# A decoder layer with retrieval over 16,384 experts: top keys a step later over four score banks, and a gate spread shared by VectorE and GpSimd

## Chip, cores and metric

The kernel runs on one core of a Trainium2 chip. The metric is the device time of one execution in microseconds (us). Engines are named TensorE (PE; its weight loads PEld), VectorE (DVE), ScalarE (ACT), GpSimd (POOL) and SyncE (SP, which only issues DMAs here).

## What is computed

For 1024 tokens of width 1024, one layer: a token-mixing sublayer (one input projection, an RG-LRU branch and a gated MLP branch, merge, output projection, layer norm), then product-key retrieval over 128 x 128 experts and a second layer norm. The retrieval is what the change touches:

```
q = (x @ wq).reshape(t, 8 heads, 2, 128)
scores = einsum('thpd,hpnd->thpn', q, sub_keys)            # 128 keys per half head
s1, i1 = top_k(scores[:, :, 0], 16);  s2, i2 = top_k(scores[:, :, 1], 16)
top_s, pos = top_k(all 256 sums s1 + s2, 16);  idx = i1 * 128 + i2 at pos
gate = softmax(top_s)
h = einsum('thkd,td->thk', u_tab[idx], x)
out = einsum('thk,thkd->td', gelu(h) * gate, v_tab[idx])
```

All data are float32.

## The kernel before

The tokens go through the mixing sublayer in two halves of 512 (four blocks of 128 each). The retrieval has two forms. The first six blocks are *sparse*: for each head, the 16 chosen rows of U and V are gathered from memory for every token. The last two blocks (256 tokens) are *dense*: their gates are spread into a full 16,384 x 256 matrix, and all of U and V passes through TensorE in 128 tiles.

**The sparse loop** sets the order of everything. It runs over 96 half-heads H (16 for each block), eight rows (slots s) each. In each H:
- GpSimd gathers the U rows of H, then the V rows of H-1, 512 KB a slot (`gather_u`, `gather_v`); each waits until its ring slot is free.
- VectorE takes eight dot products (`dot`), forms `weights(H-1)`, does the phase of H (other work placed by hand), then its own share of the sum over V rows (`combine`), and at even H the choice of the next head's experts (`select`).
- ScalarE does the gelu of the dots, makes diagonal matrices of the weights (`diagonals(H-1)`), evacuates a finished block (`evacuate`, at H 16, 32, 48, 64), then its phase.
- TensorE does its phase, then adds each remaining slot, `diag @ v_row`, into two PSUM banks (`combine`, L1066). `by_vector(H)` says how many slots VectorE takes: 2 in H 18 to 31 and 34 to 47, all 8 from H 72, else none.

**The phases** put the second half's work beside the loop: projections and mixing from H 10 to 47 (`a1`, `a2_step`, `a3`), then queries, scores and top keys of 16 tiles in H 48 to 59 (`a4`, `A4_LATER`). In step t TensorE projects tile t and makes the scores of tile t-1 (L1046), ScalarE copies the query of tile t-1, and VectorE does `top_keys` of tile t-2, all in the same H. The scores go through two banks. `pick` (`PICKS`) combines top keys into experts and gates for the dense blocks.

**The spread** (H 67 to 72, `SPREADS`) makes the dense gate matrix in 32 groups q of eight tokens. For each token it needs two matrices of one-hot rows: `left` (one-hot of the first key, times the gate) and `right` (one-hot of the second key); one matmul of them for each token (`spread`, L1089) gives its 128 x 128 gates. VectorE makes `left` (L1518, L1521); ScalarE makes `right` as relu(1 - (count - key)^2) (L743, L746) and copies the result to `stage` (`spread_out`, L756). Both are double buffered. TensorE does the group of slot s right behind its combine of slot s of the half-head before. SyncE writes `stage` to memory in eight parts of 2 MB.

**The dense tiles** (from H 73) run beside the rest of the sparse loop. TensorE does U of tile i, then V of tile i-3 (`AHEAD` = 3; L1100, L1109). Between them ScalarE takes a gelu (`tile_gelu`) and VectorE multiplies by the gates read back from memory (`tile_gates`, L1532), each at fixed places in its loop. SyncE's queue asks, in this order, for U of tile i (once U of tile i-4 is used), every fourth tile for the gates of four tiles, and for V of tile i (once V of tile i-4 is used). U, V and the gate tiles have four, four and two buffers.

Of the kernel before, what the change touches and what calls it, by code (L numbers as in the profile page):

```python
# [37 lines left out]
ALU = mybir.AluOpType  # L38
# [7 lines left out]
P = 128  # L46
# [56 lines left out]
PICKS = {51: (0,), 53: (1,), 55: (2,), 57: (3,), 59: (4,), 60: (5, 6), 61: (7, 8), 62: (9, 10),  # L103
         63: (11, 12), 64: (13, 14), 65: (15,)}
# [64 lines left out]
def build(nc, x, x_t, w_mix, w_gb, w_v, w_out, w_q, ws_t, bs, chan_d, ln_d, peer_u, peer_v, u_t,  # L169
          x1_d, g_d, out):  # L170
    with ExitStack() as ctx:
# [44 lines left out]
        h_last = sb("h_last", [P, CT])  # L216
        gg, rr, ii = (sb(n, [P, HALF]) for n in ("gg", "rr", "ii"))
# [41 lines left out]
        left = [over_w(f"left{i}", [P, SPREAD, P], D * i) for i in range(2)]  # L259
        right = [over_w(f"right{i}", [P, SPREAD, P], D * (2 + i)) for i in range(2)]  # L260
# [3 lines left out]
        stage = [over_late(f"stage{i}", [P, NKEY, STAGE], NKEY * STAGE * i) for i in range(2)]  # L264
        dv = [over_late(f"dv{i}", [P, D], D * i) for i in range(4)]
        da = [t[:, i * DT:(i + 1) * DT] for t in (gg, rr) for i in range(2)]
        dgt = [t[:, :].rearrange("p (k a t) -> p k a t", k=NSTAGE, a=4) for t in (x1_next, x1_now)]
# [54 lines left out]
        left_ready, right_ready, spread_mm, spread_ev = (  # L322
            sem(n) for n in ("left_ready", "right_ready", "spread_mm", "spread_ev"))
# [19 lines left out]
        def first_block_of(h, t):  # L343

            return 1 if h == 0 and tile_of(h, t) < 2 else 0

# [23 lines left out]
        def _(eng):  # L370
# [96 lines left out]

            for k in range(NSTAGE):
                eng.wait_ge(spread_ev, (k + 1) * STAGE // SPREAD)
                eng.dma_start(g_d[k], stage[k % 2][:, :, :]).then_inc(g_written[k % 2], 16)  # L470
            eng.wait_ge(spread_mm, NSPREAD)
            for i in range(NKEY):
                if i >= 4:
                    eng.wait_ge(du_mm, i - 3)
                eng.dma_start(du[i % 4][:, :, :].rearrange("p k n -> p (k n)"), u_t[i]).then_inc(du_in[i % 4], 16)
                if i == 0:
                    for k in range(2):
                        eng.wait_ge(g_written[k], 16 * NSTAGE // 2)
                    eng.wait_ge(seeded, BPH)
                    eng.wait_ge(u_used, BPH * HEADS * TOPK)  # L480
                if i % 4 == 0:
                    if i >= 8:
                        eng.wait_ge(da_ready, i - 4)
                    eng.dma_start(dgt[i // 4 % 2].rearrange("p k a t -> p k (a t)"),
                                  g_d[:, :, i:i + 4, :].rearrange("k p a t -> p k (a t)")
                                  ).then_inc(dgt_in[i // 4 % 2], 16)
# [68 lines left out]
        def _(eng):  # L555
# [129 lines left out]
            def a4(h, step):  # L685
                t = step - 1
                if 0 <= t < QT:
                    eng.wait_ge(q_mm, QT * h + t + 1)
                    eng.wait_ge(sc_ev, QT * h + t + 1)
# [47 lines left out]
            def spread_right(q):  # L737

                if q >= 2:
                    eng.wait_ge(spread_mm, q - 1)  # L740
                blk, t = divmod(q * SPREAD, P)
                for k in range(SPREAD):
                    eng.activation(right[q % 2][:, k, :], count[:, :], ACT.Square, scale=-1.0,  # L743
                                   bias=by_pick[:, blk, 1, t + k:t + k + 1])
                eng.drain()  # L745
                eng.activation(right[q % 2][:, :, :], right[q % 2][:, :, :], ACT.Relu, scale=-1.0, bias=ones[:, :]  # L746
                               ).then_inc(right_ready, 1)

            def spread_out(q):

                k, t = divmod(q * SPREAD, STAGE)
                if t == 0 and k >= 2:
# [3 lines left out]
                eng.activation(stage[k % 2][:, :, t:t + SPREAD].rearrange("p a t -> p t a"),  # L756
                               ps[:, bank:bank + 2, :].rearrange("p b (t a) -> p (b t) a", a=NKEY),
# [33 lines left out]
            def phase(H):  # L791
# [26 lines left out]
                for q in SPREADS.get(H, ()):  # L818
                    spread_right(q)
# [5 lines left out]
            for H in range(NH):  # L825
# [30 lines left out]
        def _(eng):  # L856
# [174 lines left out]
            def a4(h, step):  # L1031
# [8 lines left out]
                if 0 <= t < QT:  # L1040
                    eng.wait_ge(q_ev, QT * h + t + 3)
                    eng.wait_ge(sc_ev, QT * h + t + 1)
                    if h == 0 and t == 0:
                        eng.wait_ge(ids_ready, 1)
                    for b in range(first_block_of(h, t), BPH):
                        mm = eng.matmul(ps[:, SC_BANK + t % 2, b * P:(b + 1) * P],  # L1046
# [33 lines left out]
            def spread(q):  # L1080
# [6 lines left out]
                eng.wait_ge(right_ready, q + 1)  # L1087
# [80 lines left out]
        def _(eng):  # L1168
# [97 lines left out]
            def top_keys(h, t):  # L1266
# [6 lines left out]
                best_keys([ps[:, SC_BANK + t % 2, b * P:(b + 1) * P] for b in blocks],  # L1273
# [236 lines left out]
            def spread_left(q):  # L1510
# [3 lines left out]
                if q >= 2:  # L1514
# [4 lines left out]
                                  count[:, :].unsqueeze(1).to_broadcast(cube), ALU.is_equal)  # L1519
                eng.drain()  # L1520
                eng.tensor_tensor(left[q % 2][:, :, :], left[q % 2][:, :, :],  # L1521
                                  by_pick[:, blk, 2, t:t + SPREAD].unsqueeze(2).to_broadcast(cube), ALU.mult
                                  ).then_inc(left_ready, 1)

            def tile_gates(i):

                if i >= 4:
# [3 lines left out]
                by_stage = lambda t: t.rearrange("p (k t) -> p k t", k=NSTAGE)  # L1531
                eng.tensor_tensor(by_stage(da[i % 4]), by_stage(dg[i % 4][:, :]), dgt[i // 4 % 2][:, :, i % 4, :],  # L1532
                                  ALU.mult).then_inc(da_ready, 1)
# [104 lines left out]
            def phase(H):  # L1638
# [13 lines left out]
                for t in A4_LATER.get(H, ()):  # L1652
                    a4(1, t)
# [103 lines left out]
```

## Time and profile before

| | |
|---|---|
| median of 3 runs | 3485.68 us (3475.15 to 3489.3) |
| profiled execution | 3481.64 us, span 3479.4 us |
| TensorE busy | 2977.7 us (86%), granted clock 0.935 |
| VectorE busy | 2264.4 us (65%) |
| GpSimd busy | 1765.5 us (51%) |
| ScalarE busy | 886.6 us (25%) |
| DMA | 1079.44 MB, mean 310 GB/s |

The busy shares are means over stages that differ: the first 373 us have no gathers, the sparse loop follows with the phases beside it, and the dense tiles fill the last 1100 us. What a change of one stage is worth has to be read in that stage. The granted clock is TensorE's, as a share of its full speed.

### The profile page before, as it was taken

To read this page: it belongs to the slowest core of one execution; us is meant where nothing else is said; L and a number is where in the kernel's file an instruction comes from. 1 tells how busy PE (TensorE), PEld (TensorE's weight loads), DVE (VectorE), ACT (ScalarE), POOL (GpSimd) and SP (SyncE) were. 2 spreads that over 40 slices of the span, in tenths; PEclk is the share of its full clock that TensorE was granted. 3 is DMA by queue.
4 is the path that set the end of the run, shared out by engine and by line. 5 is a ranking of instruction groups with operands and counts; after the bars stand their busy time and mean duration, and the time that the engine had idled before them with its cause. 6 is when DMAs were issued, how large, how long until landed. Compare 5 with 4: busy or idle time off the path is not lost.

```text
span 3479.4 us, 32347 instructions
## 1 busy us (share of the span) xinstructions
PE 2977.7 (86%) x8994; PEld 1677.8 (48%) x8994; DVE 2264.4 (65%) x4801; ACT 886.6 (25%) x1663; POOL 1765.5 (51%) x1595
## 2 busy tenths in 40 slices
PE   8999799999999899778778577777988898888897
PEld 7887444444444344334333233444555555555554
DVE  5555777666787668786677798674555555544555
ACT  4763121223333233121111115981000000100000
POOL 0000577777777777777456676444333343323431
PEclk9999899999999999988989789989999999999998
DMA  5222799999999999999777799779988888888885
GB/s 191 95 97 92 293 348 386 399 367 372 373 389 378 360 359 374 396 382 378 272 265 273 284 330 350 288 283 352 335 318 314 333 328 306 304 306 325 314 321 180
DMA packets 320097, 1079.44 MB, mean 310 GB/s; under 512 B 32320, under 2 KB 65088, under 8 KB 318912
## 3 DMA queue, kind: packets, MB, share of 16 engines
q0 software_dynamic: 221184, 805.40, 61.7%
q1 hardware_dynamic: 97456, 267.46, 20.9%
q10 hardware_dynamic: 1296, 4.72, 0.3%
q8 instruction: 66, 1.08, 0.1%
q14 instruction: 95, 0.78, 0.1%
HBM read 1052.29 MB, written 25.17 MB: 310 GB/s over the span
## 4 chain that ended last, share of the span: by engine, by line
PE 55%; DVE 15%; DMA 15%; issue 5%; ACT 3%; POOL 3%; DVEq 2%; ACTq 1%; SPq 0%; POOLq 0%
PE ps L1066 15%; DMA du<-u_t_dram 12%; PE ps L1100 10%; PE ps L1109 9%; PE ps L862 8%; PE ps L871 6%; DVE u_area L1538 6%; PE ps L965 3%; DMA v_rows<-peer_v_dram,id_now 2%; POOL v_rows L528 2%; ACT right L743 1%; PE ps L886 1%; DMA u_area<-peer_u_dram,id_now 1%; POOL u_area L518 1%; ACTq L745 1%
## 5 line engine op out<-in xcount | busy, mean ns | idle before, releaser
L528 POOL DMA_INDIRECT v_rows<-peer_v_dram,id_now x768 | 904.9, 1178 | 815.0 <-DVE acc L1563 438.4
L1066 PE MATMUL ps<-v_rows,diag 128*128 128x512 f32 x2080 | 967.7, 622 | 242.8 <-ACT diag L710 184.7
L518 POOL DMA_INDIRECT u_area<-peer_u_dram,id_now x768 | 831.8, 1083 | 307.2 <-issue 208.5
L1066 PEld LDWEIGHTS ps<-v_rows,diag 128*128 128x128 f32 x2080 | 408.3, 200 | 758.4 <-issue 517.0
L1538 DVE CUSTOM_DVE_ANT_0 u_area<-u_area,x_now 128x1024 f32<-128x1024 f32 x512 | 603.6, 1223 | 91.1 <-DMA u_area<-peer_u_dram,id_now 84.0
L1100 PE MATMUL ps<-v_area,du 128*128 128x256 f32 x2048 | 508.4, 405 | 162.3 <-DMA du<-u_t_dram 161.9
L1100 PEld LDWEIGHTS ps<-v_area,du 128*128 128x128 f32 x2048 | 410.7, 204 | 303.6 <-DMA du<-u_t_dram 214.6
L1563 DVE SCALAR_TENSOR_TENSOR acc<-v_rows,wact,acc 128x1024 f32<-128x1024 f32 x245 | 314.6, 1284 | 23.3 <-issue 1.6
L1538 DVE CUSTOM_DVE_ANT_0 u_area<-u_area,x_area 128x1024 f32<-128x1024 f32 x256 | 306.5, 1220 | 8.0 <-DMA u_area<-peer_u_dram,id_now 2.9
L536 POOL CAST id_now<-ids 128x16 uint32<-128x16 uint16 x48 | 26.5, 552 | 534.0 <-DVE ids L1475 533.9
L862 PE MATMUL ps<-x_area,w_area 128*128 128x512 f32 x640 | 279.9, 592 | 0.0
L764 ACT ACTIVATE dg<-ps 128x256 f32<-128x256 f32 x128 | 49.2, 384 | 839.4 <-PE ps L1100 839.1
L700 ACT ACTIVATE hact<-hdot 128x8 f32<-128x8 f32 x96 | 20.0, 209 | 921.8 <-DVE hdot L1538 921.8
L1109 PE MATMUL ps<-dv,rr 128*128 128x512 f32 x512 | 230.0, 592 | 0.0
L1109 PE MATMUL ps<-dv,gg 128*128 128x512 f32 x512 | 230.0, 592 | 0.0
L862 PE MATMUL ps<-v_area,w_area 128*128 128x512 f32 (+1 forms) x512 | 223.5, 590 | 0.7 <-ACT v_area L673 0.7
L862 PEld LDWEIGHTS ps<-x_area,w_area 128*128 128x128 f32 x640 | 121.0, 190 | 149.2 <-issue 149.2
L710 ACT ACTIVATE diag<-ident,wact 128x128 f32<-128x128 f32 x520 | 159.9, 388 | 4.2 <-PE ps L1066 0.7
L862 PEld LDWEIGHTS ps<-v_area,w_area 128*128 128x128 f32 x512 | 97.2, 192 | 116.7 <-issue 111.9
L1109 PEld LDWEIGHTS ps<-dv,rr 128*128 128x128 f32 x512 | 97.3, 190 | 96.0 <-issue 92.8
L1109 PEld LDWEIGHTS ps<-dv,gg 128*128 128x128 f32 x512 | 97.3, 190 | 95.6 <-issue 92.3
L1532 DVE TENSOR_TENSOR gg<-dg,x_next 128x256 f32<-128x256 f32 x32 | 13.6, 425 | 179.5 <-DMA x_next<-gate_scratch 97.8
(215 smaller groups left out, 3118.4 us busy)
## 6 DMA issues: line engine op xcount, KB each, us to landing
du<-u_t_dram SPq DMA_DIRECT2D x128, 512.0 KB, 7.4
dv<-peer_v_dram SPq DMA_DIRECT2D x128, 512.0 KB, 5.9
w_area<-w_mix_dram SPq DMA_DIRECT2D x64, 512.0 KB, 6.6
w_area<-w_q_dram SPq DMA_DIRECT2D x32, 576.0 KB, 7.0
gate_scratch<-stage SPq DMA_DIRECT2D x8, 2048.0 KB, 10.3
u_area<-peer_u_dram,id_now POOLq DMA_INDIRECT x768, 7.8
v_rows<-peer_v_dram,id_now POOLq DMA_INDIRECT x768, 7.3
w_area<-w_gb_dram SPq DMA_DIRECT2D x16, 640.0 KB, 5.8
```

The costliest lines, as they stand in the source:

```text
L518: eng.indirect_dma_start(u_ring[s], None, peer_u, bass.IndirectOffsetOnAxis(ap=id_now[:, H // 2 % 2, k:k + 1], axis=0)).then_inc(u_in[s], 16)
L528: eng.indirect_dma_start(v_ring[s], None, peer_v, bass.IndirectOffsetOnAxis(ap=id_now[:, H // 2 % 2, k:k + 1], axis=0)).then_inc(v_in[s], 16)
L710: eng.activation(diag[:, s, :], ident[:, :], ACT.Copy, scale=wact[:, H % 2, s:s + 1]).then_inc(diag_ready, 1)
L764: eng.activation(dg[i % 4][:, :], ps[:, TILE_BANKS[i % 4], 0:DT], ACT.Gelu_apprx_tanh).then_inc(dg_ready, 1)
L862: mm = eng.matmul(ps[:, bank, lo:], w[:, k, :], rhs[:, k, lo:], start=(k == 0), stop=(k == KT - 1))
L871: mm = eng.matmul(ps[:, bank, :], w_parts[j][a][:, k * P:(k + 1) * P], x_parts[b][:, k, :], start=(k == 0 and a + b == 0), stop=(k == KT - ...
L965: mm = eng.matmul(ps[:, bank, :], lhs(k, b), wrow(k), start=(k == 0), stop=(k == KT - 1))
L1066: mm = eng.matmul(ps[:, j, :], diag[:, s, :], v_ring[s][:, j * HALF:(j + 1) * HALF], start=False, stop=False, skip_group_check=True)
L1100: mm = eng.matmul(ps[:, TILE_BANKS[i % 4], 0:DT], du[i % 4][:, k, :], x1t[:, k, HALF - DT:], start=(k == 0), stop=(k == KT - 1))
L1109: mm = eng.matmul(ps[:, 2 + 2 * blk + j, :], da[i % 4][:, blk * P:(blk + 1) * P], dv[i % 4][:, j * HALF:(j + 1) * HALF], start=False, stop ...
L1538: eng.tensor_tensor_reduce(u_ring[s], u_ring[s], x1_of(block_of(H)), 1.0, 0.0, ALU.mult, ALU.add, hdot[:, H % 2, s:s + 1]).then_inc(u_used, 1)
L1563: eng.scalar_tensor_tensor(out=acc[:, :], in0=v_ring[s], scalar=w, in1=acc[:, :], op0=ALU.mult, op1=ALU.add).then_inc(combined, 1)
```

## The change

- `top_keys` of the second half is taken from its place in `a4` and done one H after ScalarE's copy step (`TOPK_LATER`); the second half's scores go through four banks (`sc_bank`), and the waits of TensorE and ScalarE on them are loosened to match. `PICKS` is shifted.
- `by_vector` gives VectorE one slot of eight in H 2 to 15 and three (it was two) in H 18 to 31 and 34 to 47.
- In ScalarE's loop the phase stands ahead of `evacuate` and `load_next`.
- In the spread VectorE makes both one-hots, and GpSimd multiplies the gates on (`spread_gates`), placed between its gathers. `left` moves to another area.
- The stage and the scratch in memory hold runs of four keys; `tile_gates` reads with a step of four elements.
- SyncE asks for the first four U tiles after the first part of the gates is written, and for U of tile i+4 behind the requests of tile i, once U of tile i is used. Two waits ahead of the first tiles (`seeded`, `u_used`) go.

```
+TOPK_LATER = {H + 1: [t - 1 for t in steps if 0 <= t - 1 < QT] for H, steps in A4_LATER.items()}
-PICKS = {51: (0,), 53: (1,), 55: (2,), 57: (3,), 59: (4,), 60: (5, 6), 61: (7, 8), 62: (9, 10),
-         63: (11, 12), 64: (13, 14), 65: (15,)}
+PICKS = {52: (0,), 54: (1,), 56: (2,), 58: (3,), 60: (4, 5), 61: (6, 7), 62: (8, 9), 63: (10, 11),
+         64: (12, 13), 65: (14, 15)}
...
-    return 2 if 18 <= H < 48 and H % 16 >= 2 else 0
+    if H % 16 < 2 or H >= 48:
+        return 0
+    return 1 if H < 16 else 3
...
+            return SC_BANK + t % (4 if h else 2)
...
+                if k == 0:
+                    eng.wait_ge(sc_mm, 2 * QT)
+                    for i in range(4):
+                        tile_u(i)
...
             for i in range(NKEY):
-                if i >= 4:
-                    eng.wait_ge(du_mm, i - 3)
-                eng.dma_start(du[i % 4][:, :, :].rearrange("p k n -> p (k n)"), u_t[i]).then_inc(du_in[i % 4], 16)
...
+                if i + 4 < NKEY:
+                    eng.wait_ge(du_mm, i + 1)
+                    tile_u(i + 4)
...
+            def spread_gates(q):
+
+                wait_alone(eng, left_hot, q + 1)
+                blk, t = divmod(q * SPREAD, P)
+                eng.tensor_tensor(left[q % 2][:, :, :], left[q % 2][:, :, :],
+                                  by_pick[:, blk, 2, t:t + SPREAD].unsqueeze(2).to_broadcast([P, SPREAD, P]), ALU.mult
+                                  ).then_inc(left_ready, 1)
...
                     for s in range(RING):
                         gather_u(H, s)
+                    beside = SPREADS.get(H, ())
+                    for q in beside[:2]:
+                        spread_gates(q)
                     if H:
                         for s in range(RING):
                             gather_v(H - 1, s)
+                            if s + 2 < len(beside):
+                                spread_gates(beside[s + 2])
...
-            def spread_right(q):
...
                 gelu(H)
                 if H:
                     diagonals(H - 1)
+                phase(H)
                 if p == 0 and 0 < b <= 4:
                     evacuate(b - 1)
                     if b + 1 < BPH:
                         load_next(b + 1)
-                phase(H)
...
-                                  count[:, :].unsqueeze(1).to_broadcast(cube), ALU.is_equal)
-                eng.drain()
-                eng.tensor_tensor(left[q % 2][:, :, :], left[q % 2][:, :, :],
-                                  by_pick[:, blk, 2, t:t + SPREAD].unsqueeze(2).to_broadcast(cube), ALU.mult
-                                  ).then_inc(left_ready, 1)
+                                  count[:, :].unsqueeze(1).to_broadcast(cube), ALU.is_equal).then_inc(left_hot, 1)
+                eng.tensor_tensor(right[q % 2][:, :, :], by_pick[:, blk, 1, t:t + SPREAD].unsqueeze(2).to_broadcast(cube),
+                                  count[:, :].unsqueeze(1).to_broadcast(cube), ALU.is_equal
+                                  ).then_inc(right_ready[q % 2], 1)
```

## Rows read from the trace of the kernel before

**Rows 1.** Stretches by stage: from:to, length, busy us (instructions) by engine, TensorE clock, DMA.

```profile
core 0: us, PE busy (x) PEld busy (x) DVE busy (x) ACT busy (x) POOL busy (x), PEclk, DMA share, GB/s
372.90:623.80 250.90, 243.38 (x651) 115.82 (x650) 198.06 (x729) 48.55 (x116) 174.61 (x157) 0.98 0.97 369
818.90:1574.70 755.80, 687.12 (x1633) 305.49 (x1632) 563.96 (x1032) 221.30 (x412) 566.94 (x494) 0.96 0.98 376
1574.70:1964.80 390.10, 304.29 (x767) 141.23 (x767) 265.67 (x916) 59.04 (x144) 230.11 (x205) 0.88 0.79 289
1964.80:2127.50 162.70, 114.35 (x230) 48.08 (x229) 146.43 (x361) 30.99 (x77) 124.92 (x108) 0.84 0.93 335
2127.50:2350.20 222.70, 157.76 (x703) 99.13 (x702) 156.86 (x230) 192.23 (x386) 109.35 (x101) 0.91 0.82 300
2381.60:3462.30 1080.70, 935.94 (x3064) 602.78 (x3064) 579.20 (x908) 84.17 (x183) 392.01 (x369) 0.94 0.84 312
```

**Rows 2.** Waits between 1574.7 and 1964.8: us in total, times, longest.

```profile
DVE top_v L1252 <- PE ps L1046: 102.1, 10, 16.8
```

**Rows 3.** Timeline of VectorE, H 50: start, length, instruction, idle time before.

```profile
1660.78 0.89 DVE L1252 MAX8 top_v<-ps 128x8 f32<-128x128 f32 x4 [16.14 <-PE ps L1046]
...
1666.23 0.42 DVE L1441 TENSOR_TENSOR cand<-top_v 128x256 f32<-128x256 f32 x1
...
1672.05 0.17 DVE L1475 SCALAR_TENSOR_TENSOR ids<-picked 128x16 uint16<-128x16 f32 x1
```

**Rows 4.** Timeline of TensorE after it.

```profile
1682.14 15.74 PE L1066 MATMUL ps<-v_rows,diag 128*128 128x512 f32 x32 [13.63 <-ACT diag L710]
```

**Rows 5.** Chain that ended last, 520 to 600: start, length, what.

```profile
522.84 13.74 PE ps L1066 x32
536.58 6.87 PE ps L862 x16
543.44 0.89 PE ps L1046 x8
```

**Rows 6.** Timeline of VectorE at H 32.

```profile
1194.56 0.55 DVE L1205 TENSOR_SCALAR xc<-xa,chan 128x512 f32<-128x512 f32 x1 [17.50 <-ACT xa L627]
```

**Rows 7.** Instructions by group, 2100 to 2360: busy us, mean ns, idle before.

```profile
L743 ACT ACTIVATE right<-count,by_pick 128x128 f32<-128x128 f32 x256 | 77.1, 386 | 0.0
...
L756 ACT ACTIVATE stage<-ps 128x1024 f32<-128x1024 f32 x32 | 62.4, 1950 | 0.3 <-PE ps L1089 0.3
...
L1518 DVE TENSOR_TENSOR left<-by_pick,count 128x1024 f32<-128x1024 f32 x32 | 39.1, 1223 | 57.5 <-PE ps L1089 56.9
L746 ACT ACTIVATE right<-right,ones 128x1024 f32<-128x1024 f32 x32 | 36.7, 1148 | 2.2
```

**Rows 8.** Timeline of TensorE in the spread; clock 0.5 from 2214.7 to 2225.0.

```profile
2216.35 3.78 PE L1066 MATMUL ps<-v_rows,diag 128*128 128x512 f32 x4 [4.57 <-ACT diag L710]
2222.04 3.43 PE L1089 MATMUL ps<-left,right 128*128 128x128 f32 x16 [1.91 <-ACT right L746]
```

**Rows 9.** V gathers, 2127.5 to 2350.2, from issue to landing.

```profile
DMA to landing us min/median/max: 4.0/6.1/11.3
```

**Rows 10.** Timelines: GpSimd's cast alone, and beside a dot of VectorE.

```profile
1612.46 0.21 POOL L536 CAST id_now<-ids 128x16 uint32<-128x16 uint16 x1
...
1672.14 1.22 DVE L1538 CUSTOM_DVE_ANT_0 u_area<-u_area,x_now 128x1024 f32<-128x1024 f32 x1
1672.39 1.02 POOL L536 CAST id_now<-ids 128x16 uint32<-128x16 uint16 x1 [16.17 <-DVE ids L1475]
```

**Rows 11.** GpSimd's instructions by group.

```profile
L508 POOL TENSOR_SCALAR_AFFINE_SELECT ws<-ws 128x1024 f32<-128x1024 f32 x1 | 1.1, 1092 | 21.0 <-DMA ln_gb<-ln_dram 21.0
```

**Rows 12.** Waits between 2381.6 and 3462.3.

```profile
PE ps L1100 <- DMA du<-u_t_dram: 155.5, 59, 11.2
...
DVE gg L1532 <- DMA x_next<-gate_scratch: 71.2, 7, 13.5
```

**Rows 13.** DMA issues, 2350 to 3479: count, size, median us to landing.

```profile
du<-u_t_dram SPq DMA_DIRECT2D x128, 512.0 KB, 7.4
...
x_next<-gate_scratch SPq DMA_DIRECT2D x16, 512.0 KB, 15.0
```

More of the change, by code:

```diff
@@ L216, in build @@
         h_last = sb("h_last", [P, CT])
+        gates_at = -(-nc.sbuf_base // 32) * 32
         gg, rr, ii = (sb(n, [P, HALF]) for n in ("gg", "rr", "ii"))
@@ L257, in over_late @@
             return nc.alloc_sbuf_tensor_at(name, shape, F32, offset=late_at + 4 * at)
-        left = [over_w(f"left{i}", [P, SPREAD, P], D * i) for i in range(2)]
-        right = [over_w(f"right{i}", [P, SPREAD, P], D * (2 + i)) for i in range(2)]
+        left = [t[:, :].rearrange("p (t n) -> p t n", n=P) for t in (x1_next, x1_now)]
+        right = [nc.alloc_sbuf_tensor_at("right0", [P, SPREAD, P], F32, offset=gates_at),
+                 over_w("right1", [P, SPREAD, P], 4 * D)]
         by_pick = over_w("by_pick", [P, DB, 3, P], 5 * D)
@@ L263, in build @@
         dg = [over_w(f"dg{i}", [P, DT], 4 * D + DT * i) for i in range(4)]
-        stage = [over_late(f"stage{i}", [P, NKEY, STAGE], NKEY * STAGE * i) for i in range(2)]
+        stage = [over_late(f"stage{i}", [P, NKEY // 4, STAGE, 4], NKEY * STAGE * i) for i in range(2)]
         dv = [over_late(f"dv{i}", [P, D], D * i) for i in range(4)]
         da = [t[:, i * DT:(i + 1) * DT] for t in (gg, rr) for i in range(2)]
-        dgt = [t[:, :].rearrange("p (k a t) -> p k a t", k=NSTAGE, a=4) for t in (x1_next, x1_now)]
+        dgt = [t[:, :].rearrange("p (t a) -> p t a", a=4) for t in (x1_next, x1_now)]
         dx = [over_w(f"dx{i}", [P, D], D * i) for i in range(DB)]
@@ L321, in build @@
             sem(n) for n in ("picked_all", "pick_exp", "pick_gate", "pick_t", "pick_ev"))
-        left_ready, right_ready, spread_mm, spread_ev = (
-            sem(n) for n in ("left_ready", "right_ready", "spread_mm", "spread_ev"))
+        left_hot, left_ready, spread_mm, spread_ev = (sem(n) for n in ("left_hot", "left_ready", "spread_mm", "spread_ev"))
+        right_ready = [sem(f"right_ready{i}") for i in range(2)]
         g_written = [sem(f"g_written{i}") for i in range(2)]
@@ L345, in first_block_of, with sc_bank @@
             return 1 if h == 0 and tile_of(h, t) < 2 else 0
+        def sc_bank(h, t):
+            return SC_BANK + t % (4 if h else 2)
         def x1_of(b):
@@ L466, in _, with tile_u @@
                             "a p n -> (a p) n")).then_inc(w_in[j], 16)
+            def tile_u(i):
+                eng.dma_start(du[i % 4][:, :, :].rearrange("p k n -> p (k n)"), u_t[i]).then_inc(du_in[i % 4], 16)
             for k in range(NSTAGE):
                 eng.wait_ge(spread_ev, (k + 1) * STAGE // SPREAD)
-                eng.dma_start(g_d[k], stage[k % 2][:, :, :]).then_inc(g_written[k % 2], 16)
-            eng.wait_ge(spread_mm, NSPREAD)
-            for i in range(NKEY):
-                if i >= 4:
-                    eng.wait_ge(du_mm, i - 3)
-                eng.dma_start(du[i % 4][:, :, :].rearrange("p k n -> p (k n)"), u_t[i]).then_inc(du_in[i % 4], 16)
[L476 to L480, printed above, removed]
+                eng.dma_start(g_d[k], stage[k % 2][:, :, :, :].rearrange("p g t a -> p (g t a)")
+                              ).then_inc(g_written[k % 2], 16)
+                if k == 0:
+                    eng.wait_ge(sc_mm, 2 * QT)
+                    for i in range(4):
+                        tile_u(i)
+            for k in range(2):
+                eng.wait_ge(g_written[k], 16 * NSTAGE // 2)
+            for i in range(NKEY):
                 if i % 4 == 0:
[L482 to L485, printed above, removed]
+                    eng.wait_ge(*((da_ready, i - 4) if i >= 8 else (spread_mm, NSPREAD)))
+                    eng.dma_start(dgt[i // 4 % 2].rearrange("p (k t) a -> p k (t a)", k=NSTAGE),
+                                  g_d[:, :, i * STAGE:(i + 4) * STAGE].rearrange("k p n -> p k n")
                                   ).then_inc(dgt_in[i // 4 % 2], 16)
@@ L688, in a4 @@
                     eng.wait_ge(q_mm, QT * h + t + 1)
-                    eng.wait_ge(sc_ev, QT * h + t + 1)
+                    if h and t >= 2:
+                        eng.wait_ge(sc_mm, QT * h + t - 1)
+                    elif not h:
+                        eng.wait_ge(sc_ev, QT * h + t + 1)
                     lo = first_block_of(h, t) * P
@@ L735, in dense_std @@
                 eng.activation(rstd2[:, :], rstd2[:, :], ACT.Sqrt).then_inc(dfin_std, 1)
-            def spread_right(q):
[L739 to L744, printed above, removed]
-                eng.drain()
-                eng.activation(right[q % 2][:, :, :], right[q % 2][:, :, :], ACT.Relu, scale=-1.0, bias=ones[:, :]
-                               ).then_inc(right_ready, 1)
             def spread_out(q):
@@ L755, in spread_out @@
                 bank = 2 + 2 * (q % 3)
-                eng.activation(stage[k % 2][:, :, t:t + SPREAD].rearrange("p a t -> p t a"),
-                               ps[:, bank:bank + 2, :].rearrange("p b (t a) -> p (b t) a", a=NKEY),
+                eng.activation(stage[k % 2][:, :, t:t + SPREAD, :].rearrange("p g t a -> p t g a"),
+                               ps[:, bank:bank + 2, :].rearrange("p b (t g a) -> p (b t) g a", g=NKEY // 4, a=4),
                                ACT.Copy).then_inc(spread_ev, 1)
@@ L1041, in a4 @@
                     eng.wait_ge(q_ev, QT * h + t + 3)
-                    eng.wait_ge(sc_ev, QT * h + t + 1)
+                    eng.wait_ge(sc_ev, QT * h + t + (-1 if h else 1))
                     if h == 0 and t == 0:
@@ L1086, in spread @@
                 eng.wait_ge(left_ready, q + 1)
-                eng.wait_ge(right_ready, q + 1)
+                eng.wait_ge(right_ready[q % 2], q // 2 + 1)
                 for k in range(SPREAD):
@@ L1272, in top_keys @@
                 eng.wait_ge(sc_mm, QT * h + t + 1)
-                best_keys([ps[:, SC_BANK + t % 2, b * P:(b + 1) * P] for b in blocks],
+                best_keys([ps[:, sc_bank(h, t), b * P:(b + 1) * P] for b in blocks],
                           [top_v[:, g, half_key, :] for g in pair_no],
@@ L1651, in phase @@
                     a3(1, H - A3_AT)
-                for t in A4_LATER.get(H, ()):
-                    a4(1, t)
+                for t in TOPK_LATER.get(H, ()):
+                    top_keys(1, t)
                 for n in PICKS.get(H, ()):
```

10 lines of the change are left out of this document (3 added, 7 removed).

## The prediction, on record before the result

> **What bounds the kernel now.** I cut the span at the half-heads (the loop index H, eight gathered U rows and eight V rows each) and took the table of stretches first [rows 1]: no engine bounds the whole, so each stage is read by itself. In the two long stretches before 1574.7 us TensorE is busy 97 and 91% of the time while the DMA share is 0.97 and 0.98 at 369 and 376 GB/s, so two limits lie on each other. From 1574.7 to 1964.8 (second half's query projections and top keys, H 48 to 59) both ease off, 304 of 390 us and 289 GB/s: something waits. From 2127.5 to 2350.2 (the gate spread, H 67 to 72) ScalarE is the busiest, 192 of 223 us. From 2381.6 to 3462.3 (the dense tiles) TensorE is busy 936 of 1081.
>
> The waits say who is late. In H 48 to 59 VectorE waits 102 us for the scores of L1046 [rows 2]. The timeline shows a ring: VectorE's second top keys of an even half-head sit 16.14 us until TensorE, busy with a half-head's combine, gives scores [rows 3]; then select, then the next dots; meanwhile TensorE idles 13.63 us for the next diagonals [rows 4]. In the dense stage TensorE waits 155.5 us for U tiles [rows 12], which land 7.4 us (median) after the request [rows 13]; the request goes out one TensorE tile ahead.
>
> **The change, part by part.** The sum is made against the profiled execution, 3481.6 us (span 3479.4, some 2 us outside it); the median of the runs shown, 3485.7, is 4 above. About 0.5% (17 us) is what timings of this kernel can tell from none.
>
> *Combine slots.* VectorE takes one slot of eight in H 2 to 15 (14 slots) and a third in 18 to 31 and 34 to 47 (28). Each takes 13.74/8 = 1.72 us off TensorE [rows 5], 72 in all, one diagonal off ScalarE (not its limit there), and puts an accumulate of about 1.28 us, 54 in all, on VectorE, busy 79 and 75% [rows 1]. But DMA stands at 0.97 and 0.98, and a V gather into that slot now waits in POOL's queue for VectorE's accumulate, which follows its phase, with seven gathers behind it. I take -15; bounds -60 (most of the TensorE time) and +30 (each slot costs VectorE's excess, exposed).
>
> *ScalarE's order.* Its phase goes ahead of the evacuation of a finished block. At H 32 VectorE waits 17.50 us for a copy stuck behind it [rows 6]; some 13 us come back, as the evacuation's two copies then delay only the seed. The reload of the next block, issued after it, has a whole block of cover; uncovered it would cost a landing, about 6. -13, bounds -14 and 0.
>
> *Later top keys, four banks.* The same 16 top-key steps move up to a half-head later, so their scores exist. Over H 50 to 59 (342 us) TensorE has 10 combines of 13.74 plus 14 projections of 6.87 and 15 score sets of 0.89 [rows 5], 247 us; the stretch from 372.9 has the same mix at 97% busy [rows 1], so with some landings late about 260. VectorE has about 230. Gain 80, bounds 60 and 92. What is late next is TensorE. The picks move too: one more falls in H 60 to 65, where VectorE is the limit (146 of 163 us [rows 1]): +5, a pick being a select of some 6 us [rows 3] without its last step.
>
> *One-hots and gates.* VectorE still makes two operations of 1.22 us for each group of eight tokens. ScalarE loses eight squares and a relu, 4.2 us a group [rows 7]. The multiply goes to POOL, and its place decides: POOL gathers U of H, multiplies groups q0 and q1, gathers V slot 0 of H-1, multiplies q2, gathers slot 1, multiplies q3, and so on. The multiply of q2 waits for VectorE's one-hot, which waits for the spread of q0 (double buffer); that spread stands behind TensorE's combine of slot 0, which waits for the gather of slot 0, issued just before. So a loop closes through one full DMA landing for each group from q2 on, and V gathers that ran a half-head ahead no longer do. One turn:
> - gather from issue to landing: 4.0 fastest, 6.1 median in this stretch, where eight are in flight [rows 9]; alone, but beside the 2 MB gate writes, I take 5.0.
> - TensorE combine and spread: after an idle 4.57 us they took 3.78 and 3.43 at the granted clock of 0.5 (1.2 GHz) [rows 8], 6.9 overlapped; the loop leaves it idle longer than that. With the clock back for the spread 5.5.
> - one-hot of q+2: 1.22. Then the other one-hot, also two inputs from SBUF, starts at once.
> - POOL's multiply. A cast of 16 elements took 0.21 us while VectorE ran nothing and 1.02 where it started beside a dot, ending 0.05 us after that dot [rows 10]: POOL stands behind such an operation. So another 1.22. The Trainium skill says the same, that a VectorE instruction with two SBUF inputs blocks a GpSimd one that reads SBUF (SBUF — State Buffer, Who interferes with whom); the trace agrees, and without this rule each turn would be 1.2 shorter, the stage 24.
> - the multiply itself is in no row. The nearest, one input over 128x1024, took 1.09 [rows 11]; with two inputs I take twice that, 2.2, bounds 1.1 and 4.4. The Trainium skill gives 4497 ns for 2048 elements (GPSIMD Engine Reference, Performance versus the Vector engine), an estimate of about 2.25 here; no run here shows it yet.
> - hand-overs between engines, an estimate: 0.5.
> Together 17.0. There are four such turns in H 67 to 70, three in 71, one in 72: 20, 340 us. Around them each half-head has four V and eight U gathers at 1.25 (109 us in 101 instructions [rows 1] is 1.08, plus a short pause), 15.0, the last landing (6.0), a dot (1.2) and two serial groups (2 x 4.64): 31.5, six times 189. The stage takes 529 instead of 223: +306. Bounds: turn 13.6 and outside 29.3 gives +225; turn 20 and outside 35 gives +387. Runs of four shorten ScalarE's 1.95 us copy at best to the relu's 1.15, beside an idle ScalarE: nothing.
>
> *U tiles.* Four are requested during the spread, so TensorE doesn't wait for the first ones (up to 11.2 us each [rows 12]) at the stage's start; the gate tiles still must be written and read back. -17, bounds -30 and 0. In the loop a tile is asked for with three tiles ahead, some 25 us, against landings of 7.4 [rows 13]. Removed: 155.5 us of waiting and some 20 of slow clock (granted 0.94 [rows 1]). Three quarters of it, -125: the stretch's 312 GB/s become 353, near the 376 that went with share 0.98. The price on SP's queue: a gate tile stands behind a U request and is asked for 4 us later; its landing already is 15.0 [rows 13] and VectorE waits for it. VectorE's gate reads become strided; it is idle 502 of 1081 us [rows 1], and its waits for ScalarE would take a doubling. Bounds -165 and 0.
>
> **Sum.** -15 -13 -80 +5 +306 -17 -125 = +61: 3543, and 3545 beside the median.
>
> **The rivals.**
> 1. *Short turn.* The stage is as described, but the gather alone lands in 4.2, the clock returns for the spread and the multiply costs 1.1: turn 13.6, outside 29.3, 81 less: 3462, a little faster. The other terms give 245, so it decides from a turn of (222.7 + 245 - 189)/20 = 13.9 us. For it: the fastest landing, 4.0. Against it: it needs three lows at once, and the idle pause of 4.57 us was enough for the lower clock.
> 2. *The dense gain is lost.* U tiles come early, gate tiles (15.0 us to landing) or a full DMA hold TensorE instead: gain 25 instead of 125, 3643. For it: VectorE's 71 us of waits on one of the two gate buffers [rows 12]. Against: need comes about 28 us after the request.
> 3. *The gathers keep their lead,* because the one-hots are ready before POOL asks: the stage keeps 223 and the time is 3481.6 - 245 = 3237. Against: one-hot q2 can't exist before spread q0. Only if I misread the order.
>
> **Numbers.** Forecast 0.63, short turn 0.20, dense gain lost 0.12, lead kept 0.05. The range 3425 to 3640 takes the forecast with its bounds (own range 3470 to 3610), the short turn with a full dense gain at its low end, and most of rival 2. Faster takes the two fast cases but a part of the short turn's near side (3462 is only 0.55% away): 0.22; same 0.12; slower 0.66.
>
> **What would show it.** In the changed profile: the spread stretch at 450 to 600 us, TensorE half idle there and waiting for V landings, POOL waiting for VectorE's one-hots or standing in 3 us multiplies, VectorE waiting for spreads; ScalarE idle. H 50 to 59 at about 26 us each with no wait for L1046's scores. No wait for U tiles; the dense stage 930 to 990 us. Wrong if the spread stretch is under 400, or the dense stage stays over 1050.

## The result

The changed kernel takes 3450.18 us (median of 4 runs, 3447.21 to 3451.68), the kernel before beside it 3487.49 (4 runs): a ratio of 0.9898, interval 0.9873 to 0.9924. It is 1.0% faster. The prediction was 3545 us and slower. Its range, 3425 to 3640, holds the time only at the end that was made wide for rival 1; the forecast's own range, 3470 to 3610, does not hold it, and the direction is wrong. The profiled execution took 3447.21 us, 34.4 less than the one of before (its span is 3445.5).

The table of stretches of the changed kernel, cut at the same half-heads as [rows 1] (the second joins H 18 to 47; the last is the dense stretch up to its last V tile, from its first U tile here and from its second in [rows 1]):

```profile
core 0: us, PE busy (x) PEld busy (x) DVE busy (x) ACT busy (x) POOL busy (x), PEclk, DMA share, GB/s
372.70:621.80 249.10, 237.64 (x633) 112.71 (x632) 206.91 (x735) 46.28 (x109) 178.76 (x156) 0.97 0.98 373
817.60:1559.00 741.40, 648.52 (x1519) 286.49 (x1518) 597.24 (x1060) 212.95 (x384) 567.43 (x494) 0.94 0.99 383
1559.00:1868.40 309.40, 291.21 (x761) 136.30 (x760) 262.43 (x901) 58.71 (x143) 225.50 (x206) 0.97 0.97 364
1868.40:2033.80 165.40, 111.95 (x218) 46.81 (x217) 151.87 (x376) 31.00 (x77) 128.19 (x109) 0.82 0.93 336
2033.80:2527.70 493.90, 203.04 (x719) 123.37 (x718) 172.91 (x231) 59.22 (x100) 185.10 (x131) 0.71 0.37 135
2534.50:3427.80 893.30, 887.34 (x3081) 585.72 (x3079) 599.35 (x912) 82.70 (x187) 427.01 (x377) 1.00 1.00 387
```

Beside [rows 1] this gives, in us:

| stage | before | after | difference | predicted |
|---|---|---|---|---|
| H 0 to 47 (slots, ScalarE's order) | 1202 | 1186 | -16 | -28 |
| H 48 to 59 (later top keys) | 390 | 309 | -81 | -80 |
| H 60 to 66 (picks) | 163 | 165 | +3 | +5 |
| H 67 to 72 (spread) | 223 | 494 | +271 | +306 |
| H 73 to the end | 1129 | 918 | -211 | -142 |
| sum | | | -34 | +61 |

**The spread.** TensorE is busy 203 of 494 us at a granted clock of 0.71, DMA has fallen to 135 GB/s, and ScalarE, the limit before, works 59 us. The waits in this stretch (engine and line waiting, what it waits for: us in total, times, longest):

```profile
...
PE ps L1082 <- DMA v_rows<-peer_v_dram,id_now: 290.9, 26, 21.8
POOL x_next L548 <- DVE x_next L1534: 156.7, 16, 12.6
DVE x_next L1534 <- PE ps L1105: 126.0, 10, 14.0
POOL x_now L548 <- DVE x_now L1534: 124.9, 16, 12.1
DVE x_now L1534 <- PE ps L1105: 121.3, 10, 13.2
```

The tiles x_next and x_now are the two buffers of `left` here. TensorE waits for V landings, VectorE for TensorE's spreads, GpSimd for VectorE's one-hots: the ring of the prediction. One turn of it, H 69, in the timelines (start, length, instruction, idle time before), first GpSimd, then TensorE, then VectorE:

```profile
2236.09 0.98 POOL L541 DMA_INDIRECT v_rows<-peer_v_dram,id_now  x1 [0.15 <-issue]
2247.53 2.71 POOL L548 TENSOR_TENSOR x_next<-x_next,by_pick 128x1024 f32<-128x1024 f32 x1 [10.46 <-DVE x_next L1534]
2250.39 0.98 POOL L541 DMA_INDIRECT v_rows<-peer_v_dram,id_now  x1 [0.15 <-issue]
```

```profile
2240.33 3.75 PE L1082 MATMUL ps<-v_rows,diag 128*128 128x512 f32 x4 [17.48 <-DMA v_rows<-peer_v_dram,id_now]
2243.88 2.21 PE L1105 MATMUL ps<-x_next,right 128*128 128x128 f32 x16
```

```profile
2246.12 1.22 DVE L1534 TENSOR_TENSOR x_next<-by_pick,count 128x1024 f32<-128x1024 f32 x1 [11.94 <-PE ps L1105]
2247.27 1.22 DVE L1536 TENSOR_TENSOR right<-by_pick,count 128x1024 f32<-128x1024 f32 x1
```

Gather issued 2236.09, combine starts 4.24 later, spread ends 5.76 after that (2246.09), one-hot until 2247.34, the multiply from 2247.53 to 2250.24, next gather 2250.39: a turn of 14.30 us. The four turns of this half-head took 14.3, 14.1, 13.8 and 15.5. All 20 turns of the stage, from the gather behind one multiply to the gather behind the next, take 294.5 us together, a mean of 14.7.

**The dense stage.** Against [rows 12] TensorE no longer waits for U tiles, though they take longer to land than in [rows 13]. First the waits for DMAs of VectorE, then the landings (count, size, median us from issue):

```profile
DVE gg L1546 <- DMA x_next<-gate_scratch: 124.3, 14, 23.8
...
DVE gg L1546 <- DMA x_now<-gate_scratch: 90.7, 9, 13.1
```

```profile
dv<-peer_v_dram SPq DMA_DIRECT2D x128, 512.0 KB, 12.5
du<-u_t_dram SPq DMA_DIRECT2D x124, 512.0 KB, 10.9
x_next<-gate_scratch SPq DMA_DIRECT2D x16, 512.0 KB, 17.5
x_now<-gate_scratch SPq DMA_DIRECT2D x16, 512.0 KB, 18.5
```

The matmuls of this stretch by group (busy us, mean ns, idle before) show what it consists of now:

```profile
L1116 PE MATMUL ps<-v_area,du 128*128 128x256 f32 x2048 | 462.6, 379 | 0.0
L1125 PE MATMUL ps<-dv,gg 128*128 128x512 f32 x512 | 232.1, 596 | 6.0 <-DMA dv<-peer_v_dram 6.0
L1125 PE MATMUL ps<-dv,rr 128*128 128x512 f32 x512 | 230.0, 592 | 0.0
```

The same group of U matmuls in the kernel before, from 2381.6 to 3462.3 (one tile of 16 matmuls fewer, as this stretch starts at the second tile):

```profile
L1100 PE MATMUL ps<-v_area,du 128*128 128x256 f32 x2032 | 503.2, 404 | 155.9 <-DMA du<-u_t_dram 155.5
```

### The profile page after: what moved, and what is told of

Its sections match the earlier page's. It is cut to its first block, busy times and chain, and to the rows that moved or that the text cites. A ratio compares the mean times of both kernels' runs of the same rounds, so it can differ in the third digit from the quotient of the medians.

```text
span 3445.5 us, 31722 instructions
## 1 busy us (share of the span) xinstructions
PE 2895.8 (84%) x8826; PEld 1646.6 (48%) x8826; DVE 2354.6 (68%) x4844; ACT 733.5 (21%) x1333; POOL 1877.0 (54%) x1627
## 4 chain that ended last, share of the span: by engine, by line
PE 56%; DVE 20%; DMA 9%; POOL 6%; issue 6%; DVEq 2%; ACT 1%; POOLq 0%; ACTq 0%; SPq 0%
PE ps L1116 12%; PE ps L1125 12%; PE ps L1082 12%; PE ps L878 6%; DVE u_area L1551 6%; PE ps L887 6%; DMA v_rows<-peer_v_dram,id_now 5%; DMA u_area<-peer_u_dram,id_now 3%; POOL v_rows L541 3%; DVE acc L1576 2%; POOL u_area L531 2%; PE ps L1105 1%; PE ps L902 1%; PE ps L981 1%; DVEq L1559 1%
## 5 line engine op out<-in xcount | busy, mean ns | idle before, releaser
L1082 PE MATMUL ps<-v_rows,diag 128*128 128x512 f32 x1912 | 940.6, 650 | 492.1 <-DMA v_rows<-peer_v_dram,id_now 374.5
L541 POOL DMA_INDIRECT v_rows<-peer_v_dram,id_now x768 | 929.5, 1210 | 559.4 <-DVE acc L1576 277.8
L1082 PEld LDWEIGHTS ps<-v_rows,diag 128*128 128x128 f32 x1912 | 387.8, 208 | 988.7 <-issue 857.7
L1116 PE MATMUL ps<-v_area,du 128*128 128x256 f32 x2048 | 462.6, 379 | 0.0
L1116 PEld LDWEIGHTS ps<-v_area,du 128*128 128x128 f32 x2048 | 389.1, 190 | 106.7 <-issue 60.3
L1576 DVE SCALAR_TENSOR_TENSOR acc<-v_rows,wact,acc 128x1024 f32<-128x1024 f32 x286 | 367.2, 1284 | 32.5 <-DMA v_rows<-peer_v_dram,id_now 5.6
L739 ACT ACTIVATE diag<-ident,wact 128x128 f32<-128x128 f32 x478 | 147.4, 388 | 3.3
L548 POOL TENSOR_TENSOR x_next<-x_next,by_pick 128x1024 f32<-128x1024 f32 x16 | 43.3, 2707 | 156.7 <-DVE x_next L1534 156.7
```

Of the source, the lines that this page charges most:

```text
L739: eng.activation(diag[:, s, :], ident[:, :], ACT.Copy, scale=wact[:, H % 2, s:s + 1]).then_inc(diag_ready, 1)
L1082: mm = eng.matmul(ps[:, j, :], diag[:, s, :], v_ring[s][:, j * HALF:(j + 1) * HALF], start=False, stop=False, skip_group_check=True)
L1116: mm = eng.matmul(ps[:, TILE_BANKS[i % 4], 0:DT], du[i % 4][:, k, :], x1t[:, k, HALF - DT:], start=(k == 0), stop=(k == KT - 1))
L1576: eng.scalar_tensor_tensor(out=acc[:, :], in0=v_ring[s], scalar=w, in1=acc[:, :], op0=ALU.mult, op1=ALU.add).then_inc(combined, 1)
```

## The experiments

Two questions were open: what the multiply's place costs and by which mechanism, and why the end of the kernel gave back 211 us where 142 were forecast. The smaller terms were then tried one by one.

**The multiply on VectorE.** The changed kernel with GpSimd's multiply taken back to VectorE, behind its one-hots; all else stays.

```
-                    beside = SPREADS.get(H, ())
-                    for q in beside[:2]:
-                        spread_gates(q)
...
-                            if s + 2 < len(beside):
-                                spread_gates(beside[s + 2])
...
+                eng.drain()
+                eng.tensor_tensor(left[q % 2][:, :, :], left[q % 2][:, :, :],
+                                  by_pick[:, blk, 2, t:t + SPREAD].unsqueeze(2).to_broadcast(cube), ALU.mult
+                                  ).then_inc(left_ready, 1)
```

> The changed kernel with the gate multiply of the spread on VectorE again (third operation of a group, after both one-hots); GpSimd only gathers. Theory A (the loop of a group runs through a whole V gather because the multiplies stand between the gathers in GpSimd's queue): V gathers run a half-head ahead again, the spread stretch H 67 to 72 falls from 494 us to 6 x (10.4 dots + 6 x 3.7 + selects), about 215 to 235, and the whole to about 3180 to 3200. Rival B (the spread is long because ScalarE's help is gone and VectorE alone makes the one-hots): the stretch gets longer than 494 with one more VectorE operation a group.

Measured: 3156.43 us (4 runs), ratio to before 0.906 (0.9015 to 0.9105), which is 294 below the changed kernel. Its spread stretch and its dense stretch:

```profile
2042.70:2245.20 202.50, 160.30 (x719) 103.40 (x718) 191.44 (x263) 60.22 (x101) 133.83 (x101) 0.87 0.92 339
2250.50:3140.60 890.10, 887.04 (x3081) 585.49 (x3079) 599.72 (x912) 82.48 (x187) 431.49 (x376) 1.00 1.01 387
```

494 us become 202.5, less than the 215 to 235 expected and 20 less than before the change, where ScalarE was the limit: it works 60 us now, VectorE 191 of 202.5. So the whole loss of the spread comes with the multiplies on GpSimd, at this place in its queue. The dense stretch stays as it was. This version is faster than both kernels.

**The multiplies behind the gathers.** GpSimd still multiplies, but issues all eight V gathers of the half-head first.

```
-                    beside = SPREADS.get(H, ())
-                    for q in beside[:2]:
-                        spread_gates(q)
...
-                            if s + 2 < len(beside):
-                                spread_gates(beside[s + 2])
+                    for q in SPREADS.get(H, ()):
+                        spread_gates(q)
```

> The changed kernel with GpSimd's multiplies of a half-head placed behind all its U and V gathers instead of between them. Theory A: no landing is left in the loop of a group; it is left of combine, spread, one-hot and multiply, about 8 us instead of 14, and the stretch is about 6 x (4 x 8 + 26) minus the short last ones, 310 to 330; the whole about 3275. Rival C (the multiply on GpSimd and its lock against VectorE are what costs): the stretch stays within 30 us of 494 and the whole near 3450.

Measured: 3215.78 us (2 runs), ratio 0.9232 (0.9172 to 0.9292). The stretch, and two pairs of multiplies on GpSimd's timeline:

```profile
2041.60:2298.60 257.00, 167.78 (x720) 105.26 (x719) 175.67 (x232) 60.19 (x101) 190.68 (x130) 0.82 0.69 259
```

```profile
2148.46 1.90 POOL L548 TENSOR_TENSOR x_next<-x_next,by_pick 128x1024 f32<-128x1024 f32 x1
2150.32 1.90 POOL L548 TENSOR_TENSOR x_now<-x_now,by_pick 128x1024 f32<-128x1024 f32 x1
2155.56 2.71 POOL L548 TENSOR_TENSOR x_next<-x_next,by_pick 128x1024 f32<-128x1024 f32 x1 [3.35 <-DVE x_next L1531]
2159.53 2.71 POOL L548 TENSOR_TENSOR x_now<-x_now,by_pick 128x1024 f32<-128x1024 f32 x1 [1.26 <-DVE x_now L1531]
```

Taking the gathers out from between the multiplies brings back 237 of the 271 us, with the same instructions on the same engines. That is more than the landings alone: 20 of 4.24 us are 85, an estimate. The stretch came out shorter than the 310 to 330 expected: from one group to the next it is some 4 us (2155.56 to 2159.53), as two groups are in flight, where the ring let one group pass at a time. So most of the cost was neither the multiply's length nor GpSimd as such, but that combine, spread, one-hot, multiply and landing ran one after the other. What is left, 54.5 us more than with the multiply on VectorE, is what multiplying on GpSimd costs even behind the gathers. The lines also give the price that no row of before had: 1.90 us for the multiply alone, 2.71 beside VectorE.

**The multiply twice.** The changed kernel with a second product, by a tile of ones, ahead of each multiply.

```
+                                  ones[:, 0:1].unsqueeze(2).to_broadcast([P, SPREAD, P]), ALU.mult)
+                eng.drain()
+                eng.tensor_tensor(left[q % 2][:, :, :], left[q % 2][:, :, :],
```

> The changed kernel in which GpSimd multiplies by ones first and then by the gates, so each group has two multiplies; the output is the same. Theory A with every multiply on the serial chain: each of 32 groups is longer by 1.8 (the multiply without its wait for VectorE) to 2.7 us, the stretch by 56 to 87, the whole 3506 to 3537. Rival (the multiply hides behind landings): no change, 3450.

Measured: 3520.72 us (2 runs), ratio 1.0107 (1.0042 to 1.0173). The stretch took 565.1 us, 71 more, or 2.2 for each of the 32 groups; a second multiply takes some 1.9 us and a pause of 0.2 ahead of it. So what is added to the multiply goes onto the end in full: GpSimd is on the ring. In the turn above the multiply is 2.71 of 14.30 us and the landing 4.24, so neither is most of it alone; it is the sum in series that costs.

**U three ahead, alone.** The kernel before with only the U tiles' order of requests changed.

```
-            for i in range(NKEY):
-                if i >= 4:
-                    eng.wait_ge(du_mm, i - 3)
+            def tile_u(i):
...
+            for i in range(4):
+                tile_u(i)
+            for i in range(NKEY):
...
+                if i + 4 < NKEY:
+                    eng.wait_ge(du_mm, i + 1)
+                    tile_u(i + 4)
```

> The kernel before with one change: U of tile i+4 is requested behind the requests of tile i, once U of tile i is used; the first four U tiles follow the spread as before. If the request order alone takes the waits for U and lets TensorE run the tiles at 6.9 us each, the dense stage takes about 885 to 900 instead of 1081 us and the whole about 3290 to 3300. By the prediction's own size (three quarters of the waits) 3356. If the dense stage of the changed kernel owes its speed to something else (gate layout, first tiles early): little changes, over 3400.

Measured: 3279.72 us (2 runs), ratio 0.9415 (0.9354 to 0.9477): 204 us come from this alone. The dense stretch:

```profile
2376.00:3263.70 887.70, 887.70 (x3080) 586.90 (x3080) 574.69 (x912) 80.42 (x184) 408.86 (x370) 1.00 1.01 387
```

TensorE has no pause in it, at full clock. The dense gain hangs neither on the spread nor on anything else of the change, and it is all of the wait and all of the slow clock, not three quarters. The trace of before shows why a request went out only one TensorE tile ahead: SyncE's queue stood 948 us (124 times) in front of V requests (L489), waiting for TensorE to free a V buffer, and the next U request stood behind them.

**U two ahead.** The same with the request one tile later.

```
-                    eng.wait_ge(du_mm, i + 1)
+                    eng.wait_ge(du_mm, i + 2)
```

> As the run with U requested three tiles ahead on the kernel before (3280), but the request of U of tile i+4 waits until U of tile i+1 is used: the lead shrinks from about 24 to 17 us. Landings of U in the changed kernel were 10.8 us in the median, 15.1 at three quarters and 22 at most. If the lead is what matters, some waits for U come back: 3285 to 3330. If the place in SyncE's queue is what matters (the old order put a U request right behind the V request of the tile before, and made V and gate requests wait behind it), it stays at 3280.

Measured: 3289.36 us (2 runs), ratio 0.9448 (0.9409 to 0.9487), against 3479.9 of before beside it. Next to the 204 us above it gains 191: the second tile of lead brings nearly everything. The 10 us between the two medians are too few to be told from none, since the intervals of the two ratios overlap. The waits for U that a shorter lead was expected to bring back did not come: after the first tile (6.5 us) TensorE waits for none, only a little for V:

```profile
PE ps L1115 <- DMA dv<-peer_v_dram: 10.3, 8, 5.2
```

So two tiles of lead are enough here. Lead and place in SyncE's queue are not separated by this run, as the one followed from the other in the old order.

**The first U tiles late.** The version with the multiply on VectorE, its first four U tiles requested only once all gates are written.

```
-                if k == 0:
-                    eng.wait_ge(sc_mm, 2 * QT)
-                    for i in range(4):
-                        tile_u(i)
...
+            eng.wait_ge(spread_mm, NSPREAD)
+            for i in range(4):
+                tile_u(i)
```

> The run with VectorE's multiply (3156), but the first four U tiles are requested only when all gates are written, instead of after the first eighth of them. The prediction gave the early request 17 us with a bound of 30; by it 3173. If the gate tiles' way back from memory sets the start of the dense tiles anyway, 3156 to 3161.

Measured: 3161.68 us (4 runs), ratio 0.9085 (0.9056 to 0.9114); with the early requests it was 3156.43. TensorE's first U tile waits in it:

```profile
2253.27 12.22 PE L1110 MATMUL ps<-v_area,du 128*128 128x256 f32 x48 [11.14 <-DMA du<-u_t_dram]
...
2268.76 3.62 PE L1110 MATMUL ps<-v_area,du 128*128 128x256 f32 x16
...
2275.64 3.62 PE L1110 MATMUL ps<-v_area,du 128*128 128x256 f32 x16
```

The first tile starts 17.0 us after the first dot of H 73 instead of 5.3, so the early requests take 12 us off this place. From the first dot of H 73 to that of H 95 it is 849.2 us with them and 857.3 without; the medians differ by some 5, in the range of what these runs can tell from none. From then on one U and one V tile take 6.88 us together (2268.76 to 2275.64).

**Later top keys, alone.** The kernel before with the later step, the four banks and the shifted picks.

```
+TOPK_LATER = {H + 1: [t - 1 for t in steps if 0 <= t - 1 < QT] for H, steps in A4_LATER.items()}
...
+            return SC_BANK + t % (4 if h else 2)
...
+                    if h and t >= 2:
+                        eng.wait_ge(sc_mm, QT * h + t - 1)
+                    elif not h:
+                        eng.wait_ge(sc_ev, QT * h + t + 1)
...
+                    eng.wait_ge(sc_ev, QT * h + t + (-1 if h else 1))
```

> The kernel before with the later top keys, the four score banks, their waits and the shifted picks alone. Prediction: 80 us less in H 48 to 59 and 5 more in H 60 to 65, about 3410. If the gain needs another part of the change (the slots, ScalarE's order), less: over 3440.

Measured: 3405.26 us (2 runs), ratio 0.9777 (0.9748 to 0.9805), 76 below before; -80 and +5 were predicted for the two terms it holds. H 48 to 59:

```profile
1575.00:1887.40 312.40, 294.35 (x764) 137.71 (x763) 259.60 (x897) 59.39 (x144) 233.42 (x206) 0.97 0.96 360
```

TensorE is busy 294 of 312 us: it is what is late next, as forecast.

**The small terms.** Three kernels next to each other: the changed kernel again, the same with the slots of before, the same with `evacuate` ahead of the phase.

> The changed kernel unaltered, as the yardstick for the runs beside it: 3450.

```
-    if H % 16 < 2 or H >= 48:
-        return 0
-    return 1 if H < 16 else 3
+    return 2 if 18 <= H < 48 and H % 16 >= 2 else 0
```

> The changed kernel with VectorE's share of combine slots as before (none in H 2 to 15, two in 18 to 31 and 34 to 47). The prediction gave the moved slots 15 us of gain, so this should take about 3465; if DMA and GpSimd's queue are the limit there, 3450 to 3455; if the third slot on VectorE costs, under 3450.

```
-                phase(H)
                 if p == 0 and 0 < b <= 4:
...
+                phase(H)
```

> The changed kernel with ScalarE's evacuation ahead of its phase again. The prediction gave the order 13 us at H 32, so 3463; the stages of the two profiles show a half-head pair only 5 us shorter there, by which 3455.

Measured: 3450.78 us for the changed kernel (6 runs; ratio 0.9922, 0.9899 to 0.9945), 3453.17 with the old slots (6 runs; 0.9912, 0.9894 to 0.993), 3469.63 with the old order (8 runs; 0.996, 0.9943 to 0.9978). The slots' 2 us can't be told from nothing. The order is worth some 19 by the medians, 14 by the means; the runs of the two kernels (3448 to 3466 and 3462 to 3474) overlap a little. VectorE at the place of [rows 6], first in the changed kernel, then with the old order:

```profile
1176.14 0.55 DVE L1221 TENSOR_SCALAR xc<-xa,chan 128x512 f32<-128x512 f32 x1 [1.81 <-ACT xa L653]
```

```profile
1199.69 0.55 DVE L1221 TENSOR_SCALAR xc<-xa,chan 128x512 f32<-128x512 f32 x1 [19.27 <-ACT xa L653]
```

**Do the parts add up?** On top of the kernel before: -204 (U tiles), -76 (top keys and picks), -2 (slots), -19 (order), together -301. The whole change gave -30 beside the same runs (3450.78 against 3480.86). What is left is +271. It holds the spread, whose stretch grew by 271, and the first U tiles and the new layout of the gates, which were not run by themselves on the kernel before. The version with the multiply on VectorE adds up too: -301, its spread stretch's -20 and the first tiles' -5 make -326, and it measured -327 (3156.43 against 3483.69). So the parts neither help nor hinder each other by more than some microseconds.

## Why the prediction was wrong

By its own steps:

- **The failed step: U tiles in the loop.** "Three quarters of it, -125" and "some 20 of slow clock" (three quarters of 175.5 would even be 132). The removed wait was the right mechanism; its size was wrong. The stretch shrank by 187 us (1080.7 to 893.3). Of it, 145 - 6 = 139 are TensorE's idle time (1080.7 - 935.9 of [rows 1], 893.3 - 887.3 after); 49 are busy time at a lower clock, 935.9 - 887.3, most of it in the U matmuls, 404 ns each before and 379 after. I had taken 20 for the 49: a granted clock of 0.94 over 936 busy us makes some 56, an estimate, so the row held the number. And I cut the sum to three quarters because I took 376 GB/s, the rate that went with a share of 0.98, as a ceiling. The page of the kernel before has slices above it:

```profile
GB/s 191 95 97 92 293 348 386 399 367 372 373 389 378 360 359 374 396 382 378 272 265 273 284 330 350 288 283 352 335 318 314 333 328 306 304 306 325 314 321 180
```

  The dense stretch ran at 387. The Trainium skill says that a core whose neighbour is idle can draw more than its 358 GB/s share of the memory, up to what its 16 DMA engines move, about 435 GB/s, or some 120% in practice (Perfetto Trace Analysis, Roofline); the 387 agree, being 108%. The bound of -165 was too narrow for the same reason. The price that I named came (gate tiles land in 17.5 and 18.5 us, and VectorE waits 215 us for them), but TensorE never waits for VectorE here, so it costs nothing.
- **The first U tiles: -17.** The long stretch of U tiles starts 6.8 us after the first dot of H 73; before it was 31.4, with the second tile. The early requests alone account for 12 of these 25 us in the one profile and for some 5 to 8 later on, so 17 was too much for them. The rest is the order of requests in the loop: with it alone the first three tiles run together from 15.1 us after that dot.
- **The spread: mechanism right, +306 was +271,** inside its bounds. Turn by turn, in the example above: landing 4.24 (I took 5.0), TensorE 5.76 (6.9: the clock was low for the combine, 3.75, but back within the spread, 2.21 against 3.43), one-hot 1.22, the multiply with its block 2.71 (3.42), hand-overs 0.37 (0.5): 14.3 for 17.0. The 20 turns took 294 us and not 340; the rest of the stage took 199 and not 189. The block by VectorE is shown: 1.90 alone, 2.71 beside it. It is 0.81 rather than 1.22: the multiply started 0.26 after the second one-hot did, of whose 1.22 then 0.96 were left.
- **Rival 1** named three lows, and two came (landing 4.24, clock back); the multiply didn't. Its time, 3462, is near the 3450 measured, but not for its reasons: its threshold was a turn of 13.9, and the turn was 14.7. With my -142 for the last stage the measured spread would have given 3481.6 - 34.4 + 69 = 3516, slower. The other way round, the measured last stage with my +306 for the spread would have made the sum 61 - 69 = -8, which can't be told from none. So the direction was lost in the dense loop, and the 35 us too many for the spread hid the rest of the gain.
- **Rivals 2 and 3** did not come. The gate tiles land later, but TensorE does not wait for them, as said above. The gathers did not keep their lead. In the run that gives it back to them by putting the multiplies behind them, the stage takes 257 us and the kernel 3216, near the 223 and 3237 of rival 3.
- **Later top keys** (-80, stage -81) and **the picks** (+5, +3): right in mechanism and size; one of these waits is left to VectorE:

```profile
DVE top_v L1268 <- PE ps L1062: 24.8, 7, 6.4
```

- **ScalarE's order:** -13 was 19 by the experiment. The wait at H 32 is 19.27 us with the old order and 1.81 with the new, but only part of it shows there: with the old order H 32 and 33 take 54.9 us against 47.2, and H 34 to 47 take 360.6 against 347.3. My bound of -14 looked at one wait only; what carries the gain into the later half-heads was not tried.
- **Slots:** -15 was about -2. TensorE's busy time fell (687 of 756 us to 649 of 741) and VectorE's rose, but DMA stands at 0.99 and 383 GB/s: the reason that I gave for taking less than 60 was good for nearly all of it.

So no term had a sign that the runs contradict (slots, picks and first tiles are too small to be told from none), and the sum had the wrong one, because the largest gain was cut by a fraction that no row supported, while the largest loss, put together piece by piece, came out 35 us too large.

## What to carry to other kernels

Work out the floor of a stage before the worth of removing its wait: tiles by busy time at full clock (128 x 6.88 = 881 us here) gives at once what can come back, the idle time and the slow clock that goes with it. And don't put a compute operation that waits for another engine between the gathers of the queue that feeds that engine: the same 32 multiplies cost 271 us between the gathers, 34 behind them, and with all of the work of the spread on VectorE, which had room, the stretch is 20 shorter than before the change. A sum of large terms of both signs needs the same care on both.

## What the runs showed of the hardware

- GpSimd's product of two tiles of 128x1024 (one of them broadcast) took 1.90 us alone, so the estimate of 2.2 from twice [rows 11] was high. The Trainium skill's 4497 ns for 2048 elements (GPSIMD Engine Reference, Performance versus the Vector engine) would make it about 2.25, an estimate; the measurement decides.
- The block goes both ways. GpSimd's multiply grows from 1.90 to 2.71, and VectorE's one-hot, which started while GpSimd multiplied, from 1.22 to 2.92; VectorE's timeline of the changed kernel, and GpSimd's beside it:

```profile
2229.00 1.22 DVE L1536 TENSOR_TENSOR right<-by_pick,count 128x1024 f32<-128x1024 f32 x1
2230.14 2.92 DVE L1534 TENSOR_TENSOR x_now<-by_pick,count 128x1024 f32<-128x1024 f32 x1
```

```profile
2229.26 2.71 POOL L548 TENSOR_TENSOR x_next<-x_next,by_pick 128x1024 f32<-128x1024 f32 x1 [8.55 <-DVE x_next L1534]
```

  The Trainium skill calls the shared port pair an exclusive lock, for which the order of issue decides who blocks (SBUF — State Buffer, Who interferes with whom); the end of the one-hot at 2233.06 lies 1.09 behind the multiply's at 2231.97, near the one-hot's own 1.22, and agrees.
- ScalarE's copy of 128x1024 from PSUM into `stage` took 1.02 us in runs of four where it took 1.95 before [rows 7]:

```profile
L773 ACT ACTIVATE stage<-ps 128x1024 f32<-128x1024 f32 x32 | 32.7, 1021 | 372.6 <-PE ps L1105 372.6
```
